# Position bias of near key tiles as a factor on the exponential instead of identity matmuls

**Profile.** The page is one execution under the profiler, slowest core; times in us unless marked ns, Lnnn a source line. Parts: engine busy times, 40 slices in busy tenths (PEclk is TensorE's granted clock), DMA queues, the critical chain, the costliest instruction groups (busy, mean ns, idle before and its releaser), DMA issues.

```text
span 3694.5 us, 61584 instructions; the slowest of 8 cores (3676.0 to 3694.5 us)
## 1 busy us (share of the span) xinstructions
PE 3302.8 (89%) x20198; PEld 1484.5 (40%) x20592; DVE 1286.1 (35%) x2847; ACT 1635.1 (44%) x2875; POOL 161.4 (4%) x307
## 2 busy tenths in 40 slices
PE   6677998899999999989998999989999899798998
PEld 2233443334443444334443444434444344334433
DVE  2224442343434443442433324333243332432233
ACT  2132341244425452355425553266542666466641
POOL 2120011100000000000000000000000000000000
PEclk9898998999999999999999999999999999999999
DMA  9995379833553436333552334423345122411234
GB/s 195 211 209 146 106 171 207 188 100 116 151 154 89 116 113 172 104 113 83 154 149 68 113 113 134 137 61 104 98 135 143 55 82 67 132 51 55 58 113 142
DMA packets 247883, 453.68 MB, mean 123 GB/s; under 512 B 32507, under 2 KB 55291, under 8 KB 246300
## 3 DMA queue, kind: packets, MB, share of 16 engines
q1 hardware_dynamic: 208876, 372.27, 35.0%
q0 software_dynamic: 34992, 74.23, 10.8%
q10 hardware_dynamic: 3712, 3.21, 0.3%
HBM read 434.10 MB, written 62.44 MB: 134 GB/s over the span
## 4 chain that ended last, share of the span: by engine, by line
PE 75%; ACT 8%; DMA 7%; issue 6%; DVE 3%; ACTq 1%; SPq 1%; POOL 0%; DVEq 0%; POOLq 0%; another core or an unknown queue 0%
PE psb L686 15%; PE psb L709 15%; PE psb L696 14%; PE psb L849 10%; PE psb L875 7%; PE psb L851 5%; PE psb L901 3%; PE psb L723 3%; ACT PT L1067 2%; PE psb L783 2%; DMA W<-wd 2%; DMA W<-scr_w 1%; PE psb L675 1%; ACT QS L1072 1%; ACTq L922 1%
## 5 line engine op out<-in xcount | busy, mean ns | idle before, releaser
L1067 ACT ACTIVATE PT<-psb 128x512 bf16<-128x512 f32 (+4 forms) x1508 | 880.4, 595 | 570.9 <-PE psb L849 293.5
L696 PE MATMUL psb<-hF,W 128*128 128x512 bf16 x2730 | 756.5, 386 | 39.0 <-DVE th L1128 31.5
L686 PE MATMUL psb<-hF,W 128*128 128x512 bf16 x2723 | 760.4, 387 | 28.6 <-DVE hF L1122 12.7
L709 PE MATMUL psb<-actT,W 128*128 128x512 bf16 x2718 | 711.6, 385 | 16.0 <-DMA W<-wd 9.0
L976 ACT ACTIVATE th<-psb 128x512 f32<-128x512 f32 x352 | 210.1, 597 | 681.3 <-PE psb L686 639.0
L1128 DVE SCALAR_TENSOR_TENSOR th<-th,psb 128x512 f32<-128x512 f32 x352 | 241.4, 686 | 690.8 <-ACT th L976 690.5
L849 PE MATMUL psb<-QS,KS 128*128 128x512 bf16 x996 | 377.8, 380 | 44.5 <-ACT QS L1072 44.0
L875 PEld LDWEIGHTS psb<-Vs,PT 128*128 128x128 bf16 x4224 | 244.8, 97 | 374.2 <-issue 219.9
L686 PEld LDWEIGHTS psb<-hF,W 128*128 128x128 bf16 x2816 | 249.0, 99 | 296.9 <-issue 81.3
L696 PEld LDWEIGHTS psb<-hF,W 128*128 128x128 bf16 x2816 | 247.9, 99 | 295.6 <-issue 83.4
L875 PE MATMUL psb<-Vs,PT 128*128 128x65 bf16 x4224 | 300.2, 193 | 69.6 <-ACT PT L1067 58.8
(11 more groups left out here) (160 smaller groups left out, 2508.2 us busy)
## 6 DMA issues: line engine op xcount, KB each, us to landing
W<-scr_wg SPq DMA_DIRECT2D x308, 256.0 KB, 2.7
W<-scr_wu SPq DMA_DIRECT2D x308, 256.0 KB, 2.8
W<-scr_wd SPq DMA_DIRECT2D x224, 256.0 KB, 2.7
W<-scr_w SPq DMA_DIRECT2D x224, 128.0 KB, 4.0
W<-scr_wd SPq DMA_DIRECT2D x112, 192.0 KB, 2.4
W<-scr_wfm SPq DMA_DIRECT2D x84, 256.0 KB, 4.3
outT<-xb POOLq DMA_DIRECT2D x64, 256.0 KB, 2.7
W<-scr_wo SPq DMA_DIRECT2D x56, 256.0 KB, 2.6
```

What stands on the lines that cost most here:

```text
L686: mm = pe.matmul(psb[bank_of["gate", n, f]][:, :], lhsT=wt[:, k, :], rhs=hF[:, k, :], start=k == 0, stop=k == 7)
L696: mm = pe.matmul(psb[bank_of["up", n, f]][:, :], lhsT=wt[:, k, :], rhs=hF[:, k, :], start=k == 0, stop=k == 7)
L709: mm = pe.matmul(psb[bank_of["dn", n, d]][:, :], lhsT=wt[:, f - 8 * s, :], rhs=actT[:, f, :], start=f == 0, stop=f == NF - 1)
L1067: act.activation(out=PT[t % 4][0:m, :], in_=psb[bank_of["sc", t]][0:m, :], func=AF.Exp, scale=0.125).then_inc(*S["ex"].up(t))
```

**Old kernel.**

| what | value |
|---|---|
| time, median of 2 runs | 3697.84 us (3696.65 to 3699.03) |
| profiled execution, its time | 3696.41 us |
| its span (slowest core) | 3694.5 us |
| TensorE matmul busy | 3302.8 us, 89% of the span, 20198 matmuls |
| ScalarE busy | 1635.1 us, 44% |
| VectorE busy | 1286.1 us, 35%, 2847 instructions |
| chain that ended last, TensorE's share | 75% |
| chain, the line of the bias matmuls (L851) | 5% |
| chain, the line of the weighing (L875) | 7% |
| chain, the exponential (L1067) | 2% |
| granted TensorE clock, means of the cores | 0.969 to 0.975 |

**Task.**

```python
s_s = (jnp.einsum('bghqd,bgqksd->bghqks', qb, kb, preferred_element_type=jnp.float32) * SCALE
       + rb[g6, h6, t5_bucket(dist_s)[:, :, None]])
s_s = jnp.where(valid_s, s_s, NEG)
p_s = jax.nn.softmax(s_s.reshape(bsz, G, Hg, Q_BLOCK, -1), axis=-1).reshape(s_s.shape)
...
s_w = (jnp.einsum('bghqd,bgkd->bghqk', qb, kwb, preferred_element_type=jnp.float32) * SCALE
       + rb[:, :, t5_bucket(dist_w)])
p_w = jax.nn.softmax(jnp.where(valid_w, s_w, NEG), axis=-1)
```

**Modification.** The two bfloat16 tables TD (key tile c) and TS1 (tile c-1), a high part and a rest each, become one float32 table each that holds exp(bias), made by ScalarE while the first FFN runs. TW4 (window tile c-4) becomes a 0/1 mask. On those tiles the bias matmuls go; the exponential writes float32 into one of two tiles E32, and VectorE multiplies it with the table into PT, which the weighing matmuls wait for. The compressed tile keeps its two matmuls. E32 shares its memory with the tiles rq, and sqb now shares that of PT; the mask is loaded by another queue.

```diff
+def near(tile):
+
+    return {0: "TD", 1: "TS", 4: "TW" if tile.kind == "w" else None}.get(tile.c - tile.keys) if tile.kind != "c" else None
...
         G[-1][1].append(("ex", t))
+        if near(TILES[t]) is not None:
+            G[-1][1].append(("bm", t))
         lag.append(t)
...
-    TD = [sb("TD%d" % i, [128, 2, 4, 128], BF16) for i in range(2)]
-    TS1 = [sb("TS1%d" % i, [128, 2, 4, 128], BF16) for i in range(2)]
+    TD = sb("TD", [128, 2, 4, 128], F32)
+    TS1 = sb("TS1", [128, 2, 4, 128], F32)
...
+    sqb = PT[0:2]
+    E32 = rq
...
             return [TCn[0][:, g, :, :], TCn[1][:, g, :, :]] if tile.keys is None else []
-        if tile.keys == tile.c:
-            return [TD[0][:, g, :, :], TD[1][:, g, :, :]]
-        if tile.keys == tile.c - 1:
-            return [TS1[0][:, g, :, :], TS1[1][:, g, :, :]]
-        if tile.kind == "w" and tile.keys == tile.c - 4:
-            return [TW4[:, :].unsqueeze(1).to_broadcast([128, 4, 128])]
         return []
...
-            q.wait_ge(*S["ex"].at(t))
+            q.wait_ge(*S["ex" if near(tile) is None else "bm"].at(t))
             for h in range(4):
                 mm = pe.matmul(bank[:, wid * h:wid * h + wid], lhsT=PT[t % 4][0:m, 128 * h:128 * h + 128],
...
+        def tabs():
+            q.wait_ge(*S["tabld"].all())
+            for g in range(2):
+                for ti, table in enumerate((TD, TS1)):
+                    act.activation(out=table[:, g, :, :], in_=stage[3 * g + ti][:, :].rearrange("p (h q) -> p h q", h=4),
+                                   func=AF.Exp).then_inc(*S["tabx"].up(g, ti))
...
         def ex(t):
             m = TILES[t].m
             q.wait_ge(*S["sc"].at(t))
-            act.activation(out=PT[t % 4][0:m, :], in_=psb[bank_of["sc", t]][0:m, :], func=AF.Exp, scale=0.125).then_inc(*S["ex"].up(t))
+            out = PT[t % 4]
+            if near(TILES[t]) is not None:
+
+                i = NEAR.index(t)
+                if i >= 2:
+                    q.wait_ge(*S["bm"].at(NEAR[i - 2]))
+                out = E32[i % 2]
+            act.activation(out=out[0:m, :], in_=psb[bank_of["sc", t]][0:m, :], func=AF.Exp, scale=0.125).then_inc(*S["ex"].up(t))
...
+        def bm(t):
+            tile = TILES[t]
+            which = near(tile)
+            table = (TD if which == "TD" else TS1)[:, tile.g, :, :] if which != "TW" else TW4[:, :].unsqueeze(1).to_broadcast([128, 4, 128])
+            q.wait_ge(*S["ex"].at(t))
+            q.wait_ge(*S["tabx"].all())
+            v.tensor_tensor(out=PT[t % 4][:, :].rearrange("p (h q) -> p h q", h=4), in0=E32[NEAR.index(t) % 2][:, :].rearrange("p (h q) -> p h q", h=4),
+                            in1=table, op=ALU.mult).then_inc(*S["bm"].up(t))
```

More of the change, by code:

```diff
@@ L100, in _static_consts @@
     j = np.arange(128)[None, :]
-    c["c_tw4"] = np.where(p > j, 0.0, -8.0 * BIG).astype(np.float32)
+    c["c_tw4"] = (p > j).astype(np.float32)
     s = np.arange(T)
@@ L169 @@
 COMPUTE = (
-    "memset tabmm tabcp tabs0 tabs wst hbmm hbias "
+    "memset tabmm tabcp tabs0 tabs tabx wst hbmm hbias "
     "sq ssum ln rt h xf gate up th t act dmm dn "
@@ L173 @@
     "cw hadd hg htr hcp ctail kc kc32 kcs kbd kln kex kct vm vca vc vcs "
-    "sc ex pvc pvw pvs lmax lrec imp max1 mrep max2 ns coef yb0 nst qm wrec wcoef wtmp yb1 srec scoef stmp yb2 ytr yc "
+    "sc ex bm pvc pvw pvs lmax lrec imp max1 mrep max2 ns coef yb0 nst qm wrec wcoef wtmp yb1 srec scoef stmp yb2 ytr yc "
     "om oa"
@@ L464 @@
 PLAN = plan()
+NEAR = [t for t, tile in enumerate(TILES) if near(tile) is not None]
 USES = []
@@ L506, in build @@
     th = [sb("th%d" % i, [128, 512], F32) for i in range(3)]
-    sqb = [sb("sqb%d" % i, [128, 512], BF16) for i in range(2)]
     vnb = [sb("vnb%d" % i, [128, 512], BF16) for i in range(4)]
@@ L524, in build @@
     vst = sb("vst", [16, 4, 64], F32)
-    TD = [sb("TD%d" % i, [128, 2, 4, 128], BF16) for i in range(2)]
-    TS1 = [sb("TS1%d" % i, [128, 2, 4, 128], BF16) for i in range(2)]
+    TD = sb("TD", [128, 2, 4, 128], F32)
+    TS1 = sb("TS1", [128, 2, 4, 128], F32)
     TCn = [sb("TCn%d" % i, [16, 2, 4, 128], BF16) for i in range(2)]
-    TW4 = sb("TW4", [128, 128], BF16)
+    TW4 = sb("TW4", [128, 128], F32)
     gates = sb("gates", [128, 4, 24], F32)
@@ L1078, in yc @@
                      in_=psb[bank_of["ytr", c]][:, :].rearrange("p (a q) -> p a q", a=4)).then_inc(*S["yc"].up(c))
-        walk(dict(tab=tab, tabl=tabl, sq=sq, ln=ln, rt=rt, th=tanh, cs=cs, u=u, qsq=qsq, qk=qk, vg=vg, vw=vw, vrs=vrs, hg=hg, hcp=hcp,
+        walk(dict(tab=tab, tabl=tabl, tabs=tabs, sq=sq, ln=ln, rt=rt, th=tanh, cs=cs, u=u, qsq=qsq, qk=qk, vg=vg, vw=vw, vrs=vrs, hg=hg, hcp=hcp,
                   kcs=kcs, kln=kln, ex=ex, qm=qm, yc=yc))
@@ L1105, in tabs @@
             for g in range(2):
[L1106 to L1111, removed]
+                src = stage[3 * g + 2][0:16, :].rearrange("p (h q) -> p h q", h=4)
+                v.tensor_scalar(out=TCn[0][0:16, g, :, :], in0=src, scalar1=8.0, scalar2=None, op0=ALU.mult).then_inc(*S["tabs0"].up(g))
+                q.wait_ge(*S["tabs0"].at(g))
+                v.scalar_tensor_tensor(out=TCn[1][0:16, g, :, :], in0=src, scalar=8.0, in1=TCn[0][0:16, g, :, :],
+                                       op0=ALU.mult, op1=ALU.subtract).then_inc(*S["tabs"].up(g))
         def hn(ni, k):
@@ L1315, in vector_program @@
         setup()
-        walk(dict(tabs=tabs, hn=hn, t=t_step, act=act_step, dr=dr_step, qk=qk, vw=vw, vn=vn, gadd=gadd, hadd=hadd, kc32=kc32_step, kct=kct,
+        walk(dict(tabs=tabs, bm=bm, hn=hn, t=t_step, act=act_step, dr=dr_step, qk=qk, vw=vw, vn=vn, gadd=gadd, hadd=hadd, kc32=kc32_step, kct=kct,
                   vc=vc, p1=p1, p2=p2, p3=p3, wc=wc, sw=sw, oa=oa))
@@ L1325, in small_constants @@
             p.dma_start(out=ident[:], in_=dr["c_ident"]).then_inc(*S["cpl"].dma("ident"))
-            p.dma_start(out=TW4[:], in_=dr["c_tw4"]).then_inc(*S["cpl"].dma("TW4"))
             p.dma_start(out=w2sb[:], in_=dr["w2"]).then_inc(*S["cpl"].dma("w2sb"))
@@ L1404, in setup @@
             const("tril", tril, dr["c_tril"])
+            const("tw4", TW4[:], dr["c_tw4"])
             for hh in range(2):
```

**After the run.** New time over old: 1.0338, so slower.

The changed kernel is slower: its time is 1.0338 times that of the kernel before (95% interval 1.0307 to 1.0368), which is 125 us on 3697.84 us. The ratios leave out executions in which the cores of one die ran at a lower clock than the rest; the others of the changed kernel took 3820 to 3831 us. Where a ratio is turned into microseconds it is multiplied by 3697.84 us.

A forecast was written before the change was run, and what follows sets the result against it. The prediction took TensorE, busy for 89% of the span, to bound the kernel. It summed 3698 - 120 (removed matmuls) + 60 (latency) = 3638 us and predicted 3636 us, range 3590 to 3700 us.

The forecast's parts named there:

- 560 bias matmuls are worth about 120 us: Near tiles, TensorE's stream: 560 of 688 bias matmuls go, each costing 0.22 us of the stream, about 120 us saved.
- The 308 multiplications take 0.69 us and load no engine to its bound: VectorE, near tiles: 308 multiplications of 128x512, 0.69 us each, some 210 us on an engine 35% busy, bounding nothing.
- Latency comes onto the path: Between exponential and weighing: multiplication and hand-over overdraw 0.34 us of slack; first tile of each near run pays, 50 to 70 us.
- In the first three blocks FFN matmuls hide the latency: First three blocks: FFN matmuls between tiles are dense enough to hide the added latency, leaving 40 other units to pay.
- The strongest case against: VectorE behind top-k and combining chains: about 190 later near tiles wait 0.5 us, select chain held up; about 3710 us.

**Why the prediction was wrong.**

The prediction was 3636 us in a range of 3590 to 3700 us, from 3698 less 120 for the removed matmuls plus 60 for waits (which is 3638). The kernel took 1.0338 times the time before, about 3823 us. Main cause: the weighing matmuls wait for the product that VectorE makes of exponential and table, 141.9 us in the trace, and these waits drop TensorE's clock from 0.970 to 0.939 on the slowest core, which makes its work slower. With the weighing moved from one to two key tiles behind the scores, and all else of the change kept, the waits on the product are 16.6 us, the clock is 0.969, and the kernel takes 0.9616 of the time before.

- **560 bias matmuls are worth about 120 us** (0.22 us each): right for TensorE's busy time, nearly right for the kernel. With the change in place but no multiplications TensorE was busy for 122 us less (3220.1 against 3342.2 us, each on a core with all matmuls on record), and the kernel took 0.9718 of the time before, 104 us less.
- **The 308 multiplications take 0.69 us and load no engine to its bound**: right. They take 0.684 to 0.692 us, VectorE is busy for 38% of the span, and all of them are still there in the fastest kernel, the one with the weighing two key tiles late.
- **Latency comes onto the path; 0.34 us of slack is overdrawn by some 0.5 us, by the first tile of each run only, 50 to 70 us in all**: the mechanism was right and this term was mis-sized; it is the first of two steps that failed. The direct waits on the product are 141.9 us, of which 16 us only replace waits on the exponential, and TensorE's idle time grew by 132 us over the kernel without multiplications. The number of waits was about right (80 to 120 expected in the later blocks, 105 found); their length was not, 1.09 us in the mean there against 0.5 us. The term counted the length of the operation and left to the queue on VectorE only "some" of 60 us. In fact the top-k and combining pieces of the same unit are dealt out beside the window tiles, and stand in VectorE's list ahead of the product of tile c-1. A product began 0.68 us in the mean after its exponential was done, and over 1 us after it in 94 of 308 cases; in one case in the last block the gap was 1.84 us, and TensorE stood for 1.91 us. With these pieces dealt out elsewhere the kernel took 1.0105 of the time before instead of 1.0338, 86 us less; with an operation of 0.16 us in the old place it took 1.0028, 115 us less than the full change and still 115 us more than without any.
- **In the first three blocks FFN matmuls hide the latency**: largely, not wholly. In the changed kernel 27.1 us of the 141.9 us fall before 1450 us, where the first three blocks are done, and 114.8 us behind it; one early wait was 3.7 us long.
- **TensorE's clock**: the sum left it out, without giving a reason, and so took the cost of a wait to be its length. This is the second step that failed: with 132 us in place of 60 us for the waits the sum would give about 3710 us, and the rest up to 3823 us is close to the slower work. The changed kernel and the one without multiplications have the same 20032 matmuls on record, and TensorE is busy for 3332.1 us in the one and 3220.1 us in the other; the idle times are 497.6 us and 365.4 us. So of 244 us between these spans 132 us are idle time and 112 us slower work. An estimate from the clock alone comes close: at two levels, 1 and one half, a mean of 0.939 puts 12.2% of 3829.7 us at the lower one, 467 us, and 0.968 puts 6.4% of 3585.5 us there, 229 us; half of the difference is 119 us. That is an upper bound, since TensorE was busy for only 366 and 166 us of these times; half of that difference is 100 us, and the other 12 us stay open. That the waits are what lowers it, and not the multiplications, follows from the kernel with the weighing two key tiles late: same multiplications, clock 0.969.
- **The strongest case against** named the right place, VectorE's order behind the top-k chain, but priced each wait at 0.5 us and came to 3710 us. There were fewer waits than its 190, but they were twice as long (1.05 us in the mean), and with the clock the true time was over a hundred microseconds higher.

**What to carry to other kernels.**

A step put between producer and consumer in a software pipeline is priced by its length and by what stands ahead of it in its engine's list, not by the load of the engine: look in the timeline at what that engine does just when the new operand gets ready, and widen the lag by one stage in the same change. Here that one edit turned a loss of 3.4% into a gain of 3.8%, of which 1.7% were to be had without the change. And a wait of TensorE can cost more than its length, here 112 us of slower work beside 132 us of idle time: compare the granted clock before and after, and the busy time of the same number of matmuls, on cores whose traces hold all of them. In the kernel before, the trace of the slowest core lacked 394 records, and its busy time was 22 to 39 us below that of the cores with all of them.

**What the runs showed of the hardware that was not expected.**

The fall of the clock comes in many short stretches that add up. On the slowest core of the changed kernel the trace has 63 stretches at the lower level, 468 us in all; in the kernel without multiplications there are 30, 230 us in all. The kernels with long waits of the weighing have the lower clocks: 351.2 us idle and 0.969 before (core 7), 365.4 us and 0.968 without multiplications, 362.8 us and 0.970 two tiles late, but 457.0 us and 0.957 with the top-k and combining pieces moved, and 497.6 us and 0.939 in the full change. Between the changed kernel and the one without multiplications the slower work (112 us) cost nearly as much as the added idle time (132 us). In the stretch of the last block shown above, TensorE was busy for 3.25 of 6 us at a clock of 0.91, and the next 6 us ran at 0.52, with TensorE busy for 4.17 us of them; it was back at 1.00 in the third.
